# Four state buffers and a written-out order for the sample tile of a hybrid decoder layer

## What was changed

The sample tile is laid out anew. Four state buffers instead of two, each loaded once and stored once; states 0 and 1 are loaded when the last projection is done, 2 and 3 after the second key head's last product. Merge weights: chunks 0 and 1 are issued after states 0 and 1 have landed, chunk 2 and gate 3 after states 2 and 3 have landed, branch 3 after the last head's `o`. The second key head's scores, transposes and values use banks 0 and 1. The denominators are made as 256 columns for each half of the partitions, so the reciprocal has 256 columns instead of 512. The masked queries (`qz`) and the value tiles are made by GpSimd at the end of tile 13's scan, in memory that the keys of tiles 12 and 13 held. ScalarE casts the states instead of GpSimd. The steps of the stretch stand in one written-out list, and the last head's `k` stands behind the output's first step.

```diff
-    for i, r in enumerate((Region(nc, sam, W + 135168), Region(nc, W + 49152, pend))):
-        k.Sst.append(r.put('Sst%d' % i, [16, 128], F32))
-        k.Ssb.append(r.put('Ssb%d' % i, [16, 128], BF16))
+    k.Sst = [r.put('Sst0', [16, 128], F32)]
+    k.Ssb = [r.put('Ssb0', [16, 128], BF16), Ssb1]
+    k.Zk = [r.put('Zk0', [16 * 136], BF16)]
+    k.Sst.append(Region(nc, kqv0 + 3072, kqv0 + 12288).put('Sst1', [16, 128], F32))
+    k.Sst.append(Region(nc, sam, W + 135168).put('Sst2', [16, 128], F32))
+    k.Sst.append(Region(nc, sst3, sst3 + 8192).put('Sst3', [16, 128], F32))
...
-    sample = ['dec', 'ck', 'kkt', 'a0', 'ntr', 'b0', 'l1', 'c0', 'l2', 'a1', 'b1', 'yl', 'c1']
...
-    for s in ('x0', 'x1', 'v0', 'v1', 'o0', 'k0', 'o1', 'k1', 'x2', 'v2', 'x3', 'o2', 'k2', 'v3', 'o3', 'k3'):
+    last = [('dec', 16), ('sx', 15), ('ck', 16), ('kkt', 16), ('s1', 15), ('a0', 16), ('a1', 16), ('ntr', 16), ('s2', 15),
+            ('b0', 16), ('l1', 16), ('sv', 15), ('b1', 16), ('l2', 16), ('c0', 16), ('sk', 15), ('yl', 16), ('c1', 16),
+            ('so', 15), ('sn', 15)]
+    plan += [('D', s, d) for s, d in last]
+    for s in ('x0', 'x1', 'v0', 'v1', 'o0', 'k0', 'o1', 'k1', 'x2', 'v2', 'x3', 'o2', 'k2', 'v3', 'o3'):
         plan.append(('S', s[0], int(s[1])))
-    plan += [('D', 'so', SAMPLE), ('D', 'sn', SAMPLE)]
+    plan += [('D', 'so', SAMPLE), ('S', 'k', 3), ('D', 'sn', SAMPLE)]
...
+def att_bank(d, g):
+
+    return 0 if d == SAMPLE and g == 1 else 2
...
         elif g == 1:
-            q.wait_ge(*S['oaS'].at(0))
+            q.wait_ge(*S['spec'].at(NDENSE - 1))
+            q.wait_ge(*S['spec'].at(NDENSE - 2))
...
-            e.matmul(bank(k, 2), lhsT=Cb(k, 'ones'), rhs=PT[:, :, 0, :], start=True, stop=False)
-            x = e.matmul(bank(k, 2), lhsT=Cb(k, 'ones'), rhs=PT[:, :, 1, :], start=False, stop=True)
+            for c in range(4):
+                r = HALVES[c % 2]
+                for x in range(2):
+                    e.matmul(k.ps[r, base, hcol(c // 2)], lhsT=k.cb[:, CB['ones'], 0:64],
+                             rhs=PT[:, :, x, :].rearrange("p q (b c t) -> p q b c t", c=4, t=8)[:, :, :, c, :],
+                             start=(x == 0), stop=(x == 1))
...
-    e.reciprocal(out=k.rdS[:, :], in_=bank(k, 2)).then_inc(*S['rden'].by(d, g))
+    base = att_bank(d, g)
+    e.reciprocal(out=k.rdS[:, :], in_=bank(k, base, 256)).then_inc(*S['rden'].by(d, g))
...
+def act_state(q, k, h):
+
+    e, S = q.e, k.sig
+    if h == 1:
+        q.wait_ge(*S['dense'].at(NDENSE - 1))
+    if h >= 2:
+        q.wait_ge(*S['scan_mm'].at('o', SAMPLE, h - 2))
+    q.wait_ge(*S['state_in%d' % h].at(h))
+    e.copy(out=k.Ssb[h % 2][:, :, :], in_=k.Sst[h][:, :, :]).then_inc(*S['ssb'].by(h))
...
 def load_merge(q, k):
-    e, S = q.e, k.sig
+    S = k.sig
     q.wait_ge(*S['dense'].at(NDENSE - 1))
-    for i in range(4):
-        b = slice(4 * i, 4 * i + 4)
-        e.dma_start(out=k.wgate[:, b, :, :].rearrange("p b c n -> p (b c n)"), in_=k.w_gate[i]).then_inc(*S['wmrg_in%d' % i].by(0))
-        e.dma_start(out=k.wbr[:, b, :, :].rearrange("p b c n -> p (b c n)"), in_=k.w_br[i]).then_inc(*S['wmrg_in%d' % i].by(1))
+    for h in range(2):
+        q.wait_ge(*S['state_in%d' % h].at(h))
+    for i in range(2):
+        load_gate(q, k, i)
+        load_branch(q, k, i)
...
+    if step == 'sn' and d == 13:
+        pool_sample_queries(q, k)
+    elif step == 'kkt' and d == SAMPLE:
+        pool_sample_keys(q, k, 0)
+        pool_sample_keys(q, k, 1)
...
+    if h < 2:
+        pool_sample_keys(q, k, h + 2)
+    if h == 1:
+        q.wait_ge(*S['state_in2'].at(2))
+        q.wait_ge(*S['state_in3'].at(3))
+        load_gate(q, k, 2)
+        load_branch(q, k, 2)
+        load_gate(q, k, 3)
...
+        sp_state_load(q, k, 0)
+        q.wait_ge(*S['scan_mm'].at('x', 11))
+        sp_state_load(q, k, 1)
...
+            if d == SAMPLE:
+                q.wait_ge(*S['att_mm'].at('c', SAMPLE, 1))
+                sp_state_load(q, k, 2)
+                sp_state_load(q, k, 3)
```

More of the change, by code:

```diff
@@ L252, in declare @@
     for i in range(2):
+        if i == 0:
+            kqv0 = r.at
+        else:
+            kqv1 = r.at
         k.KQV.append(r.put('KQV%d' % i, [4, 4, 3, 128], BF16))
@@ L291, in declare @@
     k.Oz, k.orn = r.put('Oz', [4, 128], F32), r.put('orn', [4, 128], F32)
+    sst3 = r.at
     k.P = [r.put('P%d' % i, [4, 256], BF16) for i in range(2)]
@@ L302, in declare @@
     r = Region(nc, sam, W + 135168)
-    k.cvd, k.qr, k.rdS = r.put('cvd', [16, 2, 128], BF16), r.put('qr', [4, 128], BF16), r.put('rdS', [512], F32)
+    k.cvd, k.qr, k.rdS = r.put('cvd', [16, 2, 128], BF16), r.put('qr', [4, 128], BF16), r.put('rdS', [256], F32)
     k.vdup = r.put('vdup', [2, 128], BF16)
[L305 to L308, removed]
+    k.ck = Region(nc, last, end).put('ck', [16, 128], BF16)
+    k.kcT = Region(nc, last + 4352, end).put('kcT', [16, 128], BF16)
+    k.qz = Region(nc, kqv1, kqv1 + 6144).put('qz', [16, 128], BF16)
     r = Region(nc, sam, W + 135168)
     k.scraw = r.put('scraw', [1536], F32)
-    k.Sst, k.Ssb, k.Zk = [], [], []
-    for i, r in enumerate((Region(nc, sam, W + 135168), Region(nc, W + 49152, pend))):
-        k.Sst.append(r.put('Sst%d' % i, [16, 128], F32))
-        k.Ssb.append(r.put('Ssb%d' % i, [16, 128], BF16))
-        if i == 1:
-            k.Zk.append(r.put('Zk1', [16 * 136], BF16))
+    r = Region(nc, W + 45056, pend)
+    Ssb1 = r.put('Ssb1', [16, 128], BF16)
+    k.Sst = [r.put('Sst0', [16, 128], F32)]
[4 more added lines that the diff above has]
+    k.Sst.append(Region(nc, sst3, sst3 + 8192).put('Sst3', [16, 128], F32))
     r = Region(nc, last, end)
-    k.Zk.insert(0, r.put('Zk0', [16 * 136], BF16))
+    k.Zk.append(r.put('Zk1', [16 * 136], BF16))
     k.kdm = r.put('kdm', [16, 128], BF16)
@@ L350, in declare @@
         sig(name, 16)
-    for name in ('state_in', 'state_out', 'Xn_in', 'h1_out', 'oa_out', 'ob_out', 'hC_in', 'oC_in'):
+    for name in ('Xn_in', 'h1_out', 'oa_out', 'ob_out', 'hC_in', 'oC_in'):
         for i in range(2):
@@ L354, in declare @@
     for i in range(4):
+        sig('state_in%d' % i, 16)
+        sig('state_out%d' % i, 16)
         sig('Xr_in%d' % i, 16)
@@ L458, in mixer_plan @@
             parts[4 * gi - 5 + j] = u[j * n:(j + 1) * n]
-    sample = ['dec', 'ck', 'kkt', 'a0', 'ntr', 'b0', 'l1', 'c0', 'l2', 'a1', 'b1', 'yl', 'c1']
     at = []
-    for d in range(-1, 16):
+    for d in range(-1, 15):
         lists = []
@@ L464, in mixer_plan @@
             lists.append(('scan', [('D', s, d) for s in SCAN]))
-        if d + 1 == SAMPLE:
-            lists.append(('sample', [('D', s, SAMPLE) for s in sample]))
-        else:
+        if d >= -1:
             lists += [('prep', [('D', s, d + 1) for s in PREP]), ('attention', [('D', s, d + 1) for s in ATT])]
@@ L753, in pe_attention @@
             for half in range(2):
-                e.matmul(bank(k, 2 + half), lhsT=Cb(k, 'ident'), rhs=k.cs[:, CS['ms00'] + 4 * half:CS['ms00'] + 4 * half + 4, :],
+                e.matmul(bank(k, base + half), lhsT=Cb(k, 'ident'), rhs=k.cs[:, CS['ms00'] + 4 * half:CS['ms00'] + 4 * half + 4, :],
                          start=True, stop=False)
@@ L758, in pe_attention @@
                     for b4 in range(4):
-                        e.matmul(k.ps[:, 2 + half, c2 * 256:c2 * 256 + 128], lhsT=k.qz[rows, qd * 4 + b4, :],
+                        e.matmul(k.ps[:, base + half, c2 * 256:c2 * 256 + 128], lhsT=k.qz[rows, qd * 4 + b4, :],
                                  rhs=k.kcT[rows, qd * 4 + b4, :], start=False, stop=False)
-                    e.matmul(k.ps[:, 2 + half, c2 * 256 + 128:c2 * 256 + 256], lhsT=k.qr[rows, qd, :], rhs=k.kT[sl][rows, 128:256],
+                    e.matmul(k.ps[:, base + half, c2 * 256 + 128:c2 * 256 + 256], lhsT=k.qr[rows, qd, :], rhs=k.kT[sl][rows, 128:256],
                              start=False, stop=False)
                     for lo in range(2):
-                        x = e.matmul(k.ps[:, 2 + half, c2 * 256:c2 * 256 + 1], lhsT=Cb(k, 'ident'), rhs=k.sks[:, lo, g:g + 1],
+                        x = e.matmul(k.ps[:, base + half, c2 * 256:c2 * 256 + 1], lhsT=Cb(k, 'ident'), rhs=k.sks[:, lo, g:g + 1],
                                      start=False, stop=(c2 == 1 and lo == 1))
@@ L786, in pe_attention @@
             PT = k.PT[g][:, :, :].rearrange("p (c x) n -> p c x n", x=2)
-            e.matmul(bank(k, 2), lhsT=Cb(k, 'ones'), rhs=PT[:, :, 0, :], start=True, stop=False)
-            x = e.matmul(bank(k, 2), lhsT=Cb(k, 'ones'), rhs=PT[:, :, 1, :], start=False, stop=True)
-            e.matmul(bank(k, 3), lhsT=k.vdup[:, g, :], rhs=PT[:, :, 1, :], start=True, stop=False)
+            for c in range(4):
[4 more added lines that the diff above has]
+                             start=(x == 0), stop=(x == 1))
+            e.matmul(bank(k, base + 1), lhsT=k.vdup[:, g, :], rhs=PT[:, :, 1, :], start=True, stop=False)
             for b in range(16):
```

(108 more changed lines are left out.)

11 lines of the change are left out of this document (5 added, 6 removed).

## What the kernel has to compute

```python
# branch A: window attention over 128 cached rows and the 8 own ones, with a sink, two key heads, four query heads on each
s = einsum('...qkgd,...skd->...kgqs', q, kc) * 64 ** -0.5
e = exp(where(mask, s, -inf) - m)
p = e / (sum(e) + exp(sink - m))
oa = einsum('...kgqs,...skd->...qkgd', p, vc)
# branch B: gated DeltaNet, 4 heads, 128 x 128 state for each sequence and head, one chunk of 8 tokens
v_new = v_u - k_cum @ s0
o = q_dec @ s0 + qk @ v_new
s1 = s0 * g_tot + k_dec.T @ v_new            # the new state, an output
ob = rms_norm(o, dn_out_norm) * silu(zb)
# merge
merged = sigmoid(ga) * (oa @ w_branch_a) + sigmoid(gb) * (ob @ w_branch_b)
m = merged @ w_out
```

## Baseline

| | us |
|---|---|
| median of 3 runs | 2096.6 (2095.67 to 2097.76) |
| profiled execution | 2091.3 |
| its span, slowest core (core 7) | 2089.8 |
| spans of the eight cores | 2068.8 to 2089.8 |
| granted TensorE clock of the cores | 0.945 to 0.950 |
| PE busy | 1861.7 (89%) |
| DVE, ACT, POOL busy | 780.5, 795.4, 405.9 |

### Its profile

How to read it: one execution, slowest core, us unless ns; L and a number is a source line. 1 busy time by engine, 2 the same in 40 slices (tenths; PEclk the granted TensorE clock), 3 DMA queues, 4 the chain that set the end, 5 groups by cost and what they waited for, 6 DMA issues and landing times.

```text
span 2089.8 us, 38316 instructions; the slowest of 8 cores (2068.8 to 2089.8 us)
## 1 busy us (share of the span) xinstructions
PE 1861.7 (89%) x14255; PEld 1072.1 (51%) x14255; DVE 780.5 (37%) x1413; ACT 795.4 (38%) x1588; POOL 405.9 (19%) x460
## 2 busy tenths in 40 slices
PE   5999989999859789798889873599999999999997
PEld 2444445555325556566567762355444444455553
DVE  2233233332344555555655544223433232222221
ACT  2324232432355465466555630135442223232221
POOL 1010000010212212222314243323332010101001
PEclk9999999999989999899998985699999999999999
DMA  8962140217200000000004056574389220201111
GB/s 157 187 155 90 36 129 21 91 50 158 64 26 24 7 10 29 6 10 14 7 9 43 13 88 170 163 160 154 127 168 197 91 91 21 91 21 71 40 42 41
DMA packets 66012, 160.55 MB, mean 77 GB/s; under 512 B 15395, under 2 KB 33315, under 8 KB 60806
## 3 DMA queue, kind: packets, MB, share of 16 engines
q1 hardware_dynamic: 48886, 107.12, 15.5%
q0 software_dynamic: 16944, 50.97, 15.0%
HBM read 168.37 MB, written 42.65 MB: 101 GB/s over the span
## 4 chain that ended last, share of the span: by engine, by line
PE 75%; DVE 7%; ACT 6%; issue 6%; DMA 3%; POOL 3%; DVEq 0%; SPq 0%; ACTq 0%; POOLq 0%; another core or an unknown queue 0%
PE ps L587 15%; PE ps L590 15%; PE ps L644 11%; PE ps L716 6%; PE ps L1066 5%; PE ps L553 3%; PE ps L1111 3%; PE ps L1073 3%; PE ps L875 2%; PE ps L905 1%; DMA Xr<-x_p 1%; DVE acc L1558 1%; PE ps L880 1%; ACT P L1331 1%; PE ps L507 1%
## 5 line engine op out<-in xcount | busy, mean ns | idle before, releaser
L587 PE MATMUL ps<-hT,wup 128*128 128x384 bf16 (+1 forms) x1760 | 362.5, 349 | 14.2 <-DMA wup<-w_up 6.6
L590 PE MATMUL ps<-hT,wup 128*128 128x384 bf16 (+1 forms) x1760 | 360.7, 348 | 0.0
L1493 DVE TENSOR_TENSOR actT<-ps,sg 128x384 bf16<-128x384 f32 (+1 forms) x220 | 134.2, 611 | 479.1 <-PE ps L590 413.3
L1834 POOL TENSOR_TENSOR Xr<-Xr,tmp 128x1024 f32<-128x1024 f32 x51 | 119.7, 2346 | 982.6 <-DVE tmp L1462 943.6
L1177 ACT ACTIVATE sg<-ps 128x384 bf16<-128x384 f32 (+1 forms) x220 | 117.0, 533 | 418.6 <-PE ps L587 415.9
L644 PE MATMUL ps<-wdn,actT 128*128 128x512 bf16 x1144 | 251.0, 379 | 8.1 <-DVE actT L1493 8.1
L587 PEld LDWEIGHTS ps<-hT,wup 128*128 128x128 bf16 x1760 | 172.1, 98 | 167.1 <-issue 19.1
L590 PEld LDWEIGHTS ps<-hT,wup 128*128 128x128 bf16 x1760 | 172.7, 98 | 152.7 <-issue 2.1
L716 PE MATMUL ps<-hB,wfm 128*128 128x512 bf16 (+1 forms) x840 | 185.3, 369 | 16.9 <-ACT acc L1229 7.6
L644 PEld LDWEIGHTS ps<-wdn,actT 128*128 128x128 bf16 x1144 | 110.6, 98 | 140.3 <-issue 11.2
L1160 ACT ACTIVATE junk<-ps 128x512 bf16<-128x512 f32 x102 | 60.8, 596 | 246.0 <-PE ps L644 161.1
(11 more groups left out here) (260 smaller groups left out, 2545.9 us busy)
## 6 DMA issues: line engine op xcount, KB each, us to landing
wup<-w_up POOLq DMA_DIRECT2D x22, 1024.0 KB, 25.9
x_d<-Xr SPq DMA_DIRECT2D x34, 512.0 KB, 4.9
Xr<-x_d SPq DMA_DIRECT2D x34, 512.0 KB, 4.4
Xr<-x_p SPq DMA_DIRECT2D x18, 512.0 KB, 5.5
Xn<-x_d SPq DMA_DIRECT2D x17, 512.0 KB, 5.1
y_p<-Xr SPq DMA_DIRECT2D x16, 512.0 KB, 2.7
Xn<-x_p SPq DMA_DIRECT2D x14, 512.0 KB, 7.1
wdn<-w_down POOLq DMA_DIRECT2D x4, 1536.0 KB, 62.0
```

What stands on the lines that cost most here:

```text
L587: x = e.matmul(bank(k, b, T), lhsT=k.wup[:, j, 0, c, :], rhs=k.hT[:, c, 0:T], start=(c == 0), stop=(c == 7))
L590: x = e.matmul(bank(k, b + 1, T), lhsT=k.wup[:, j, 1, c, :], rhs=k.hT[:, c, 0:T], start=(c == 0), stop=(c == 7))
L1493: e.tensor_tensor(out=k.actT[:, j, 0:T], in0=bank(k, (i % 3) * 2 + 1, T), in1=k.sg[i % 2][:, 0:T], op=ALU.mult).then_inc(*S['actT'].by(w, ...
L1834: e.tensor_tensor(out=k.Xs4[s], in0=k.Xs4[s], in1=normed(k, ph, n), op=ALU.add).then_inc(*S['x_add'].by(ph, n))
```

## Measured

New time over old: 0.9881, so faster.

The changed kernel takes 2068.8 us (median of 4 runs, 2067.3 to 2070.8) where the kernel before takes 2096.6: the ratio is 0.9881 with a 95% interval of 0.9866 to 0.9895, so 22 to 28 us. The profiled execution took 2067.5 us, its slowest core 2065.9.

A forecast was written before the change was run, and what follows sets the result against it. No engine was taken to bound the stretch of about 134 us, but a dependency chain through all engines and transfers. Gains of 51 us less 8 us coming back give 43 us: 2054 us predicted, range 2040 to 2074.

The forecast's parts named there:

- The stretch is a chain, no engine bounds it, and all else only shifts: Last projection to the merge's steady matmuls, about 134 us: dependencies through all engines and transfers bound it; TensorE's work around it shifts.
- State loads, store and reload off the chain, 21 us: Sample tile's scan: head 1's state load (6.5 us) and store and reload between head pairs (8.0 and 6.9) go.
- the last head's update off the way to the output, 7 us: End of the sample tile's scan: the last head's state update no longer precedes the output, saving about 7 us.
- Queries made beforehand 10 us: Sample tile's attention: masked queries made in advance remove a wait of 8.6 us; estimated gain 10 us.
- second key head side by side 8 us: Sample tile's attention: the second key head's scores no longer wait for the first one's end; estimated gain 8 us.
- reciprocals 3 us: Sample tile's attention: two reciprocals of 3.4 us each halve, saving 3 us.
- casts 2 us: Sample tile's states: their casts leave GpSimd's queue, saving 2 us.
- What comes back, 8 us, for states 2 and 3 and for GpSimd's waits: Same stretch: transfers nearly fill it; some 5 us waiting for states 2 and 3, a few for GpSimd; 8 us deducted.
- The route to the other side: Scan and merge: GpSimd stalls on states, heads wait 8 us each, last weights 20 us; 2100 us. Chances: within 0.2% 0.02, slower 0.04.

## Afterwards

### Why the kernel got faster, and why by less than predicted

The main cause of the gain is that the states of the sample tile's last two heads no longer wait for the stores of the first two. With that wait alone put back, the kernel takes 0.9969 of the time before instead of 0.9881, that is 18 of the 25 us of gain are gone, and the scan of the sample tile takes 53.2 us instead of 33.0.

43 us were forecast and 25 came. The shortfall has two causes of like size. The 4 MB of state stores now fall into the few microseconds in which the output of the sample tile has to be stored and read back: from that output to the merge it takes 25.8 us instead of 13.7, and without the stores 15.0 (7 us of the whole time by the ratios). And GpSimd's work on the masked queries was put ahead of a product that the chain needs: the stretch between the outputs of tiles 13 and 14 grew from 29.0 to 38.2 us, and with that work moved behind tile 15's keys it is 29.0 again (8 us of the whole time by the ratios). A smaller part is a gain that was forecast too large, that of the second key head.

Point by point:

- **The stretch is a chain, no engine bounds it, and all else only shifts.** Right for the kernel before. From the issue of the output weights' load to the end it takes 738.1 us before and 738.3 after. But after the change full DMA engines lengthen the end of the stretch (next to last point).
- **State loads, store and reload off the chain, 21 us, and the last head's update off the way to the output, 7 us.** Right as a mechanism and nearly in size. From the first product of the scan to the output it went from 62.2 to 33.0 us, 29.2 us less; with only the store and reload between the pairs of heads put back, 20.2 of them are lost again. Single shares of the other 9 us (one load, the casts, the last update) were not run apart.
- **Queries made beforehand 10 us, second key head side by side 8 us, reciprocals 3 us, casts 2 us.** Too large: from tile 14's output to the first product of the scan it went from 50.1 to 35.9 us, 14.2 less. The mis-sized term is the second key head: with the two heads in turn again this stretch is 2.8 us longer, not 8. Side by side the second head ended 4.0 us earlier and the first 5.3 us later, in a stretch where TensorE was 17.1 of 20 us busy at a granted clock of 0.66. The reciprocals went from 3.36 to 1.75 us each, 3.2 together, as forecast. The wait for the queries, 8.6 us before, is gone; the 10 us forecast for it and the 2 us for the casts were not run apart.
- **What comes back, 8 us, for states 2 and 3 and for GpSimd's waits.** This is the step that failed; 21.3 us came back, most of it for two other reasons. First, the queries' work was counted as a gain only. GpSimd does its 9.3 us (1194.3 to 1203.6) ahead of tile 15's decay product, for which VectorE waited 12.9 us and TensorE 7.9; tile 13's output to tile 14's took 38.2 us instead of 29.0. With that work behind tile 15's keys the 29.0 are back and the kernel takes 0.9841 of the time before instead of 0.9881. Second, the transfers. The prediction said that they "nearly fill" the stretch, and then charged the states' loads (5 us; the cast did wait 5.1) but not the small store behind the state stores: mean of the eight cores it was issued 7.6 us after its data were ready (0.1 before) and took 7.6 us to land (3.8 before), 11.3 of the 12.1 us.
- **The route to the other side**, GpSimd standing still for states and each head waiting for a transfer again, did not show: GpSimd's own waits for states were 3.7 us in all, and only one cast waited for a state. TensorE did wait 20.4 us in the merge, but for the sample tile's output and not for the last weights.

That the 12.1 us come from the state stores rests on two runs. Without them 10.8 are gone. With only the last of them issued later, 3.0 are, and the output's store then took 10.9 us to land on the slowest core. So both the place in SyncE's queue and the bytes in flight count, and their shares were not parted further. Whether the merge could start without the second group's data stays open: the run that let it off also let 5 MB of weights start beside those data, the small load took 37 to 40 us instead of 6 to 8, and TensorE waited 23.4 us for it.

The row that bears on it is the store of one state, 1 MB: it landed in 5.1 us before and in 20.7 after (medians of four), when GpSimd's weights and the other states were in flight beside it. The Trainium skill, page "DMA: Bandwidth & Descriptors", section "Issuing engines are not separate DMA queues", says that transfers issued by different engines run on the same 16 DMA engines and interleave; the trace agrees with that. The same section calls the time to issue one usually small beside the transfer. Here the four issues of the state stores took 0.4, 13.5, 6.7 and 5.5 us on SyncE with the DMA engines 0.99 to 1.04 busy, and the measurement decides.

The five marks (outputs of tiles 13, 14 and 16, first product of the scan, issue of the output weights) account for 22 us on the mean core, where the slowest core of the two profiled executions differs by 23.9 and the ratio gives 25 (22 to 28). The cores reach the stretch at different times (tile 13's output at 1177.8 to 1195.8 us before, 1183.3 to 1193.3 after), and a few microseconds of the difference in the slowest core are of that kind; they were not traced to the change.

### What to carry to other kernels

When waits are taken out of a stretch, add up its transfers and divide by the new, shorter length before counting the gain: here the DMA engines went from 0.31 to 0.62 busy to 1.0, and the next small transfer behind the large ones became the wait. Bulk stores that nobody reads soon belong behind the small store that the next stage reads, in the queue and in time; here one of four put behind gave 3.0 us, and all four left out 10.8. Bulk loads do not belong beside such a small load either: with 5 MB of weights issued within a microsecond or so of it, one took 38 us where it took 8. Work moved ahead of its stage is charged to the engine that does it: find a hole in that engine's timeline first, since 9 us ahead of a chain's product cost 9 us, and the same work behind tile 15's keys cost nothing.

### What the runs showed of the hardware that was not expected

- Issuing a transfer is not always short: SyncE's four issues for 4 MB of stores took 26.1 us of the 32.3 from 1278.7 to 1311.0 (the rest is mainly a wait of 6.0 us for the second state) with the DMA engines at 0.99 to 1.04, where the same four took 0.4, 1.5, 0.4 and 0.4 us before. What stands behind them in that queue is late. Full DMA engines alone do not make an issue long: the kernel before issued a 1 MB load of a state in 0.84 us at 1249.6 us, with the DMA engines at 1.01 between 1240 and 1260 us, and that load took 22.1 us to land. Each of the long issues came while another 1 MB transfer of the same queue had not landed; whether that is what it takes was not run.

```profile
1278.65 32.32 SPq L2353 DMA_DIRECT2D nd_s<-Sst  x4
1311.07 3.24 SPq L2365 DMA_DIRECT2D ob_d<-obst  x1
```

The issues of the state stores before (ns, shortest, median, longest):

```profile
L2268 SPq DMA_DIRECT2D nd_s<-Sst x4: 372/380/1511, 1294.2 to 1333.6; - x4
```

- ScalarE casts a state of 128x2048 from f32 to bf16 as fast as GpSimd did: 1898 against 1889 ns each.
- The granted clock of TensorE was at its lower level in the scan before and after (0.51 between 1260 and 1280 us on core 0, that is 1.2 GHz, with 8.1 and 10.0 us of 20 busy). It was on its way up with the merge's first matmuls (0.88 between 1300 and 1320 us), and back at 0.50 between 1320 and 1330 us, in the wait for transfers, when TensorE did nothing. The first eight gate matmuls behind that wait took 2.7 us where the next eight took 1.3, so such a wait costs a little more than its length.
